# Attention on one core: values as the stationary operand, probabilities normalised while they are transposed

### What is the reference?

```python
proj = x @ w_in                     # attention q, k, v and four HGRN2 blocks
# attention, 8 heads of 64; with 512 tokens every query sees its whole causal past
logits = q @ k.T * 64 ** -0.5 + t5_bias         # causal
a = softmax(logits) @ v
r = hgrn2(...)                      # gated recurrence, normed and gated
mix = concat([a, r], axis=-1) @ w_o
x = layer_norm(alpha * x + mix)
x = layer_norm(alpha * x + hier_moe(x))         # 16 experts, most of the time
```

### What does the change do?

Where a unit's block of probabilities was transposed against the identity, it is now multiplied with a diagonal matrix that holds the inverse row sums; VectorE makes the inverses for two units at a time, and GpSimd makes the diagonal matrices, eight of them in a rotation. The product with the values has its operands exchanged: the values are stationary, the transposed probabilities move, and the result comes out already transposed, head by head into one half of the partitions, 128 columns for a query block. So the scaled copy `mix_a` and its transposes fall away, and VectorE makes both the high and the low part of the attention result out of PSUM, one pair of heads at a time. The order on TensorE becomes scores of step n, values of step n-6, diagonal products of step n-4; scores alternate between two pairs of PSUM banks, the warming matmuls within the loop are gone and those at its start are more.

```diff
--- before.py
+++ after.py
@@ -46,6 +46,7 @@
 OV_SLOTS = [0, 1, 2, 9, 10, 11]
 ROWS = SEQ + CAP
 EARLY = 4
+DIAGS = 8
 
 UNIT = 2048
 RING = 12
@@ -171,7 +172,7 @@
         ak_lo = nc.alloc_sbuf_tensor_at("ak_lo", [P, PAIRS, SEQ], F32R, offset=ring_at + 5 * 4 * UNIT)
         av = flat(7).rearrange("p (i c) -> p i c", i=T)
         strips = ring[:, 8:10, :].rearrange("p a (h n) -> p (a h) n", n=SEQ)
-        mix_a = misc[:, 1024:3072].rearrange("p (i c) -> p i c", i=T)
+        diag = misc[:, 3072:4096].rearrange("p (n c) -> p n c", c=P)
         qz = misc[:, 3072:5120].rearrange("p (a c h t) -> p a c h t", a=PAIRS, c=NCH, h=2)
         strip_sb = misc[0:HEADS, 3072:3072 + STRIP]
         x_res = ring[:, 9:11, :].rearrange("p a (b d) -> p (a b) d", d=D)
@@ -204,6 +205,15 @@
         yb = misc[:, 3072:5120].rearrange("p (b d) -> p b d", b=2)
 
         NU = HEADS * T
+
+        def score_bank(n):
+
+            step = n // 2
+            return (4 if step == 0 or step % 2 == 1 else 2) + n % 2
+
+        def mix_bank(n):
+
+            return (4, 5, 2, 3)[n]
 
         def unit(n):
 
@@ -308,7 +318,7 @@
         s_prod, s_copied, s_qkhi, s_qklo, s_av = sem("s_prod"), sem("s_copied"), sem("s_qkhi"), sem("s_qklo"), sem("s_av")
         s_sq, s_ms, s_sqrt, s_gate = sem("s_sq"), sem("s_ms"), sem("s_sqrt"), sem("s_gate")
         s_tab, s_strip, s_stripsb, s_stripd, s_strips = sem("s_tab"), sem("s_strip"), sem("s_stripsb"), sem("s_stripd"), sem("s_strips")
-        s_score, s_logit, s_prob, s_pt, s_ptsb, s_pv, s_mixa = sem("s_score"), sem("s_logit"), sem("s_prob"), sem("s_pt"), sem("s_ptsb"), sem("s_pv"), sem("s_mixa")
+        s_score, s_logit, s_prob, s_diag, s_pt, s_ptsb, s_pv = sem("s_score"), sem("s_logit"), sem("s_prob"), sem("s_diag"), sem("s_pt"), sem("s_ptsb"), sem("s_pv")
         s_mixt, s_mixthi, s_mixtlo = sem("s_mixt"), sem("s_mixthi"), sem("s_mixtlo")
         s_router, s_wsum, s_part, s_logt = sem("s_router"), sem("s_wsum"), sem("s_part"), sem("s_logt")
         s_wo, s_xres, s_lnw, s_var, s_std, s_x1 = sem("s_wo"), sem("s_xres"), sem("s_lnw"), sem("s_var"), sem("s_std"), sem("s_x1")
@@ -330,6 +340,7 @@
         s_wnow, s_acc, s_ylast, s_ylo = sem("s_wnow"), sem("s_acc"), sem("s_ylast"), sem("s_ylo")
         s_comb, s_zsum, s_nmu, s_rstd = sem("s_comb"), sem("s_zsum"), sem("s_nmu"), sem("s_rstd")
         s_xo, s_lolast = sem("s_xo"), sem("s_lolast")
+        s_prec = sem("s_prec")
         s_outadd = sem("s_outadd")
 
 
@@ -549,6 +560,18 @@
             for r in range(SEQ // P):
                 pool.dma_start(slot_dram[r * P * NE:(r + 1) * P * NE, :].rearrange("(p e) r -> p e r", e=NE),
                                pad_i[:, :, :]).then_inc(s_pads, 16)
+
+            def inverse_diagonal(n):
+
+                h, i = unit(n)
+                col = h * T + i
+                pool.wait_ge(s_prec, n // 2 + 1)
+                if n >= DIAGS:
+                    pool.wait_ge(s_pt, n - DIAGS + 1)
+                pool.tensor_scalar(diag[:, n % DIAGS, :], ident, prec[:, col:col + 1], None, ALU.mult).then_inc(s_diag, 1)
+
+            for n in range(NU):
+                inverse_diagonal(n)
 
             def gather(e):
 
@@ -835,16 +858,20 @@
             def scores(n):
 
                 h, i = unit(n)
-                if n >= 2:
+                if n == 2:
                     pe.wait_ge(s_logit, n)
-                if i == 0:
+                elif n >= 6:
+                    pe.wait_ge(s_logit, n - 2)
+                if n == 4:
+                    pe.wait_ge(s_qklo, 2 * PAIRS)
+                elif i == 0:
                     pe.wait_ge(s_qklo, PAIRS + h // 2 + 1)
                 qs, ks = slice(i * P, (i + 1) * P), slice(0, P * (i + 1))
                 passes = [(aq_hi, ak_hi), (aq_hi, ak_lo), (aq_lo, ak_hi)]
                 for m, (q, k) in enumerate(passes):
                     for par in range(2):
                         rows = slice(64 * par, 64 * par + 64)
-                        last = pe.matmul(psum[:, 4 + par, ks], q[rows, h // 2, qs], k[rows, h // 2, ks], start=(m == 0), stop=(m == 2),
+                        last = pe.matmul(psum[:, score_bank(n + par), ks], q[rows, h // 2, qs], k[rows, h // 2, ks], start=(m == 0), stop=(m == 2),
                                          skip_group_check=True)
                         if m == 2:
                             last.then_inc(s_score, 1)
@@ -853,61 +880,57 @@
                 h, i = unit(n)
                 if n >= 2:
                     pe.wait_ge(s_ptsb, n - 1)
-                if i == 2:
-                    keep_warm(5, 6 + n % 2)
-                pe.wait_ge(s_prob, n + 1)
+                pe.wait_ge(s_diag, n + 1)
                 for j in range(i + 1):
-                    last = pe.transpose(psum[:, 6 + n % 2, j * P:(j + 1) * P], p_buf(h, i)[:, j * P:(j + 1) * P], ident)
+                    last = pe.matmul(psum[:, 6 + n % 2, j * P:(j + 1) * P], p_buf(h, i)[:, j * P:(j + 1) * P], diag[:, n % DIAGS, :],
+                                     start=True, stop=True, skip_group_check=True)
                 last.then_inc(s_pt, 1)
 
             def values(n):
+
                 h, i = unit(n)
-                pe.wait_ge(s_ptsb, n + 1)
+                a = h // 2
+                pe.wait_ge(s_ptsb, n + 2)
                 if n == 0:
                     pe.wait_ge(s_qklo, 2 * PAIRS)
+                if a >= 2 and i == 0:
+                    pe.wait_ge(s_mixtlo, a - 1)
                 for j in range(i + 1):
-                    last = pe.matmul(psum[:, i, h * DH:(h + 1) * DH], pt_buf(h, i)[:, j * P:(j + 1) * P], av[:, j, h * DH:(h + 1) * DH],
-                                     start=(j == 0), stop=(j == i), skip_group_check=True)
-                last.then_inc(s_pv, 1)
+                    for par in range(2):
+                        last = pe.matmul(psum[64 * par:64 * par + 64, a % 2, i * P:(i + 1) * P], av[:, j, (h + par) * DH:(h + par + 1) * DH],
+                                         pt_buf(h + par, i)[:, j * P:(j + 1) * P], start=(j == 0), stop=(j == i), skip_group_check=True)
+                        if j == i:
+                            last.then_inc(s_pv, 1)
 
             def mix_transpose(n):
 
-                k = (4 + n) % KD
-                src = mix_r if k >= 4 else mix_a
                 pe.wait_ge(s_mixr, T)
-                if n < 2:
-                    pe.wait_ge(s_logit, NU)
-                elif n < 4:
-                    pe.wait_ge(s_ptsb, NU)
-                else:
-                    pe.wait_ge(s_mixa, T)
+                pe.wait_ge(s_logit, NU)
                 for i in range(T):
-                    last = pe.transpose(psum[:, (4 + n) % 8, i * P:(i + 1) * P], src[:, i, (k % 4) * P:(k % 4 + 1) * P], ident)
+                    last = pe.transpose(psum[:, mix_bank(n), i * P:(i + 1) * P], mix_r[:, i, n * P:(n + 1) * P], ident)
                 last.then_inc(s_mixt, 1)
 
             for n in range(0, NU + 4, 2):
+                if n == 2:
+                    keep_warm(12, 6)
                 if n < NU:
                     scores(n)
-                if n == NU:
-                    mix_transpose(0)
-                    mix_transpose(1)
-                if 2 <= n < 6:
+                if 2 <= n < 8:
                     pe.wait_ge(s_qklo, 2 * PAIRS)
                     if n == 2:
                         pe.wait_ge(s_router, 2)
-                        pe.matmul(psum[:, 3, 0:2 * KD * NL], ones, wg_b.rearrange("p r k n -> p (r k n)"), start=True, stop=True).then_inc(s_wsum, 1)
-                    keep_warm(10, 2)
+                        pe.matmul(psum[:, 1, 0:2 * KD * NL], ones, wg_b.rearrange("p r k n -> p (r k n)"), start=True, stop=True).then_inc(s_wsum, 1)
+                    keep_warm(10, 0)
                 if n == 10:
                     pe.wait_ge(s_router, 5)
+                if n >= 6:
+                    values(n - 6)
                 for n2 in (n - 4, n - 3):
                     if 0 <= n2 < NU:
-                        values(n2)
-                for n2 in (n - 2, n - 1):
-                    if 0 <= n2 < NU:
                         probs_t(n2)
-
-            mix_transpose(2)
-            mix_transpose(3)
+                if n >= NU:
+                    mix_transpose(n - NU)
+                    mix_transpose(n - NU + 1)
 
             def y_transpose(i, chunks=range(KD)):
 
@@ -944,18 +967,18 @@
                                  q == 0 and kk == 0, q == WO_UNITS - 1 and kk == 1)
                 return last
 
-            pe.wait_ge(s_mixtlo, 2)
+            pe.wait_ge(s_mixtlo, PAIRS + 1)
             for half in range(2):
                 wo_part(0, 2, half)
-            for n in range(4, KD):
-                mix_transpose(n)
-            pe.wait_ge(s_mixtlo, 4)
+            values(NU - 2)
             for half in range(2):
                 wo_part(0, 3, half)
+            pe.wait_ge(s_mixtlo, PAIRS + 3)
+            for half in range(2):
+                wo_part(0, 1, half)
```

(91 more changed lines are left out.)

### What did one profiled run look like?

The page is one execution under the profiler, slowest core; times in us unless marked ns, Lnnn a source line. Parts: engine busy times, 40 slices in busy tenths (PEclk is TensorE's granted clock), DMA queues, the critical chain, the costliest instruction groups (busy, mean ns, idle before and its releaser), DMA issues.

```text
span 647.4 us, 9796 instructions
## 1 busy us (share of the span) xinstructions
PE 619.1 (96%) x3751; PEld 498.3 (77%) x3751; DVE 473.8 (73%) x549; ACT 377.4 (58%) x403; POOL 110.4 (17%) x79
## 2 busy tenths in 40 slices
PE   9998999999999999999979999999999999999991
PEld 7877788887767788887657878888888888888870
DVE  3758398893555523545688988889888888889957
ACT  3658333332124667421437778877787778787745
POOL 0013222390000000000058342110111111110000
PEclk9998999999999999999989999999999999999997
DMA  8732123224204100585669999999999999999654
GB/s 331 261 129 70 66 66 121 76 72 71 66 1 128 69 2 1 220 365 207 236 200 418 417 386 384 398 390 391 391 390 391 390 396 405 405 394 391 238 163 130
DMA packets 42557, 155.77 MB, mean 241 GB/s; under 512 B 11939, under 2 KB 12147, under 8 KB 30236
## 3 DMA queue, kind: packets, MB, share of 16 engines
q1 hardware_dynamic: 37500, 138.40, 54.7%
q0 software_dynamic: 5024, 16.92, 10.1%
HBM read 139.96 MB, written 15.34 MB: 240 GB/s over the span
## 4 chain that ended last, share of the span: by engine, by line
PE 81%; DVE 6%; DMA 5%; issue 4%; ACT 3%; POOL 1%; DVEq 0%; POOLq 0%; ACTq 0%
PE psum L636 22%; PE psum L638 21%; PE psum L637 21%; PE psum L869 3%; DMA acc_dram<-misc,slots 3%; PE psum L749 2%; PE psum L1019 2%; PE psum L645 2%; DMA ring<-acc_dram 1%; PE psum L847 1%; PE psum L1036 1%; PE psum L779 1%; PE psum L860 1%; DMA misc<-x_dram,first 1%; DVE ring L1514 1%
## 5 line engine op out<-in xcount | busy, mean ns | idle before, releaser
L1708 DVE TENSOR_TENSOR w_lo<-ring,w_hi 128x2048 fp32r<-128x2048 f32 x95 | 216.7, 2298 | 23.3 <-ACT w_hi L1310 23.2
L636 PE MATMUL psum<-w_hi,act_hi 128*128 128x512 f32 x544 | 221.2, 407 | 4.7 <-ACT ring L1222 1.9
L638 PE MATMUL psum<-w_hi,act_lo 128*128 128x512 f32 x544 | 213.2, 392 | 0.0
L637 PE MATMUL psum<-w_lo,act_hi 128*128 128x512 f32 x544 | 212.9, 391 | 0.0
L1310 ACT ACTIVATE w_hi<-ring 128x2048 fp32r<-128x2048 f32 x96 | 182.3, 1916 | 24.6 <-PE psum L638 24.5
L636 PEld LDWEIGHTS psum<-w_hi,act_hi 128*128 128x128 f32 x544 | 102.7, 189 | 33.0 <-DVE w_lo L1708 5.3
L638 PEld LDWEIGHTS psum<-w_hi,act_lo 128*128 128x128 f32 x544 | 102.4, 188 | 22.2
L637 PEld LDWEIGHTS psum<-w_lo,act_hi 128*128 128x128 f32 x544 | 102.6, 189 | 18.7
L1469 DVE TENSOR_TENSOR w_lo<-ring,w_hi 128x2048 fp32r<-128x2048 f32 x17 | 41.9, 2463 | 32.5 <-ACT w_hi L1159 32.4
L590 POOL DMA_INDIRECT acc_dram<-misc,slots x15 | 24.0, 1601 | 200.3 <-ACT misc L1360 191.2
L1159 ACT ACTIVATE w_hi<-ring 128x2048 fp32r<-128x2048 f32 x17 | 32.5, 1914 | 41.5 <-PE psum L638 40.8
(11 more groups left out here) (240 smaller groups left out, 721.9 us busy)
## 6 DMA issues: line engine op xcount, KB each, us to landing
ring<-in_w_gate SPq DMA_DIRECT2D x32, 1024.0 KB, 13.7
ring<-in_w_up SPq DMA_DIRECT2D x32, 1024.0 KB, 16.1
ring<-in_w_down SPq DMA_DIRECT2D x32, 1024.0 KB, 14.4
ring<-in_w_in SPq DMA_DIRECT2D x13, 1024.0 KB, 5.4
ring<-in_w_o SPq DMA_DIRECT2D x4, 1024.0 KB, 5.7
acc_dram<-ring SPq DMA_DIRECT2D x5, 512.0 KB, 3.6
ring<-in_x SPq DMA_DIRECT2D x2, 1024.0 KB, 6.5
ring<-strip_dram SPq DMA_DIRECT2D x8, 256.0 KB, 4.5
```

What stands on the lines that cost most here:

```text
L636: pe.matmul(dst, lh, rh, start=first, stop=False, skip_group_check=True)
L637: pe.matmul(dst, lh, rl, start=False, stop=False, skip_group_check=True)
L638: return pe.matmul(dst, ll, rh, start=False, stop=last, skip_group_check=True)
L1708: dve.tensor_tensor(w_lo[:, v0 % WBUF, :], ring[:, slot, :], w_hi[:, v0 % WBUF, :].bitcast(F32), ALU.subtract).then_inc(s_lo, 1)
```

### What were the times without the change?

| | |
|---|---|
| time, median of 3 runs | 647.3 us (646.75 to 651.07) |
| the profiled execution: time, span | 649.18 us, 647.4 us |
| granted TensorE clock, mean | 0.988 |
| TensorE (PE) busy | 619.1 us, 96% of the span |
| weight loads of TensorE (PEld) busy | 498.3 us, 77% |
| VectorE (DVE) busy | 473.8 us, 73% |
| ScalarE (ACT) busy | 377.4 us, 58% |
| GpSimd (POOL) busy | 110.4 us, 17% |
| attention, first score to the last product of the values | 213.8 to 264.2 us |

### Faster or slower?

Slower: a run takes 0.99% more time than it did.

The changed kernel takes 654.7 us (653.7 to 655.8, four runs) against 648.1 us (646.8 to 651.1) of the kernel before, run beside it. The ratio is 1.0099, with a 95% interval from 1.0072 to 1.0126: slower by about one per cent, 6.5 us. The profiled execution has a span of 651.8 us; it is the fastest of the four, and the others had a lower mean granted clock (0.978 to 0.981 against its 0.984), which no trace places.

What follows compares the result with a forecast made beforehand. TensorE was taken as nearly the bound: a pair falls from 11.38 to 10.1 us, 5.2 less over four; 1.8 less after the loop, 1.1 more at the start. Sum 5.9 less: 641.5 us, range 638 to 647.

Steps and rivals of the forecast that it cites:

- Waiting of about 0.5 us a pair: TensorE in the attention loop: deeper order hides the exponentials, values now wait for both copies, so waiting stays near 0.5 us.
- the 0.6 us of waiting a pair: Kernel before, attention loop: what is left of 11.38 us a pair after TensorE's values, transposes, warming and scores.
- The warming that the change dropped from the loop: TensorE in the attention loop: ten warming matmuls a pair at 0.11 us go, 1.1 us less.
- The diagonal products, 2.2 us a pair more: TensorE in the attention loop: each transpose becomes a real fp32 product, two instructions for one, 2.2 us more a pair.
- The values of two heads in different halves of the partitions, 0.06 us an instruction: Value products on TensorE: heads write different output halves, 0.06 us at 128 columns, 2.4 us a pair, 2.4 less.
- GpSimd in time: GpSimd's diagonal matrices: under 0.5 us for a diagonal of 128, 16 us in all beside 40 us of loop.
- The way to a slower kernel that the forecast named: Attention: halves don't overlap for wider fp32 operand, diagonals late; values cost as before, transposes 8.8 us more, about 650 us.

### Why was the prediction wrong?

The forecast was 641.5 us, 5.9 less than before; measured were 654.7, 6.5 more. The main cause of the measured outcome: three times, once for each pair of heads after the first, TensorE stopped for 1.55, 1.54 and 2.02 us in front of the products with the values, because ScalarE's copies of the transposed probabilities stood in its program behind exponentials of a later step, and with two of these stops the granted clock fell, which cost another 3.2 us. With nothing but the copies put ahead of the exponentials the kernel took 646.9 us, 7.8 less than the changed kernel (7.0 by the ratios to the kernel before, run beside each), and as long as the kernel before (0.9991, 0.9971 to 1.0010).

The kernel before needs 55.8 us from the first scores to the moment when 36 products of the first quarter of w_o are left. For this stage the forecast came to 49.9 us (55.8 less 5.9), and the trace shows 61.7. The 11.8 us between them, step by step:

- **Waiting of about 0.5 us a pair.** This is the step that failed, for 3.1 us. The forecast said: "The deeper order hides the exponentials, but the values now wait for both copies, so waiting stays near 0.5." That is 2.0 us over four pairs, and the three stops alone are 5.1. The forecast named the copies, but did not ask behind what they stand in ScalarE's program. What a deeper order hides is the time from scores to their own probabilities. But it also shifted the values of a step by one, so that those of the 256-key step now come behind the first scores of the next pair. Between the end of the 512-key scores and these values TensorE has only 1.9 us of work (0.37 + 1.09 + 0.48; at the third stop no scores follow and it is 1.5), while the copies that they need stand behind both 512-key exponentials and, through them, behind two reads of scores by VectorE and its new low part: 3.4 us, from 231.7 to 235.1. In the kernel before, the 256-key values stood in the same step as the 512-key scores, and their copies behind the shorter 384-key exponentials; its four waits for the copies were 0.16 to 0.25 us. So the 0.6 us of waiting a pair from which the forecast started, a remainder, was mostly not waiting for copies. With VectorE's high and low part of a pair made four units later the three waits were 3.3 us in all and the time 648.8: that work lengthened the waits and did not make them. The order in which ScalarE runs is told by the Trainium skill too: "PSUM — Partial Sum Buffer", section "Engine vs sequencer instructions", calls the queues of ScalarE, VectorE and GpSimd strict FIFO. The trace agrees: a copy whose input was ready by 233.1 us began at 234.43.
- **The clock was no term of the forecast at all.** In the kernel before it had been 1.00 throughout this stage. In the changed one, behind the stops of 1.55 and 2.02 us it was granted 0.69 and 0.78 over four microseconds, and equal instructions took longer than at 1.00: 8 value instructions 1.12 us for 0.66, 12 diagonal ones 2.61 and 2.66 for 1.53, 8 transposes 1.39 for 0.87, 3.2 us together. With 14 warming matmuls in each of the three places, the values came no sooner, the clock stayed at 1.00 and the time was 651.7, 2.9 less (2.5 by the ratios, 3.1 in the stage). The warming that the change dropped from the loop was counted as 1.1 us a pair of pure gain. It may also have been filling places where TensorE would have stood still: in the kernel before, five warming matmuls stood ahead of each 384-key transpose while the copies needed next were still behind the 512-key exponentials. That is an inference, as no run takes them out of that kernel alone. The Trainium skill, "TensorE: Matmul & The Clock Gate", section "What's actually happening", says that the clock goes between 1.2 and 2.4 GHz by how busy TensorE has lately been. The run with warming alone agrees, with its 1.00.
- **The diagonal products, 2.2 us a pair more.** Mis-sized: two instructions for one is right, but each takes 0.124 us where the transpose took 0.11. It is 5.05 us for a pair, 2.85 more, so 2.6 us over the four pairs beyond the forecast. With plain transposes in their place the kernel took 640.8 us, 6.1 less than the one with the copies first.
- **The values of two heads in different halves of the partitions, 0.06 us an instruction.** The mechanism was right: 8 instructions of this size that stayed in one half took 1.09 us in the kernel before, 0.136 each, and alternating the halves makes it about half. The size was nearly right: an instruction takes 0.066 us in the longest group (1.06 us for 16) and more in the short ones, 2.96 us for a pair instead of 2.4, which makes 2.2 us beyond the forecast over the four pairs, still 1.8 us a pair less than before. By the Trainium skill, "TensorEngine Tiling (Array Packing)", section "Theoretical Speedup", a dimension of 64 or less can give up to twofold. The trace agrees: 0.066 is about half of the 0.136, and 1.9-fold faster than the 0.124 of a full-width diagonal product.
- **GpSimd in time:** right for the changed kernel, short in size. A diagonal takes 0.605 us and not under 0.5; the changed kernel has no wait put down to one. Once the large waits were gone, three waits for diagonals appeared, 1.1 us in all. The way to a slower kernel that the forecast named, halves that do not overlap and diagonals that come late, is thus not what happened.

These make 3.1 + 3.2 + 2.6 + 2.2 = 11.1 of the 11.8 us; the rest isn't traced to a cause. The two mis-sized terms, 4.8 us, are also most of why the order with the copies first only meets the kernel before and stays 5.4 us above the forecast.

What stays open: why the clock held after the second stop (1.54 us) and fell after the first (1.55 us). The runs show that it depends on more than the length of a stop, not on what.

### What carries over to other kernels?

When the order of one engine is made deeper, redo the order of the engines that serve it: for each wait, set TensorE's work between its two ends against all that stands ahead of the releasing instruction on the other engine, in the shortest step of the cycle and not on average. Put work that is ready (a copy out of PSUM) ahead of work that still waits for a third engine; here that was worth 7 to 8 us for three moved lines. And before warming matmuls are removed as pure cost, look at which gap each of them fills: a stop can cost its own length and then more at the lower clock, here 5.1 us of stops and 3.2 us of slower instructions.

### What did the runs show of the hardware?

- Two stops of TensorE of equal length, 1.55 and 1.54 us, and the granted clock fell after one and stayed at 1.00 after the other. Three of 3.3 us in all, the longest 1.4, left it at 1.00 in the one execution traced.
- An fp32 product of 128x128 by 128x128 takes two instructions of 0.124 us; the fp32 transpose of the same block takes one of 0.11 us. Multiplying with a diagonal matrix instead of the identity is therefore more than twice as dear.
- fp32 products with 64 stationary columns, alternating between the two halves of the output partitions, take 0.066 us an instruction at 128 moving columns.
- GpSimd's product of a 128x128 fp32 block with one number per partition takes 0.605 us, while 128x2048 with two tensors takes 3.8 us. A sixteenth of that is 0.24 us, so if the two kinds cost alike for a column, more than half of the 0.605 is not due to the columns (an estimate).
